# A two-layer decoder trunk on one core: the dense part and the router reordered by halves, and the experts' down rows issued by ScalarE

## The chip, the core and the metric

The kernel runs on one core of a Trainium2 chip. A core has five engines that run their own instruction streams and meet at semaphores: TensorE (PE, matmuls; its weight loads are listed as PEld), VectorE (DVE), ScalarE (ACT), GpSimd (POOL) and SyncE (SP, which here only issues DMAs). 16 DMA engines move data between HBM and SBUF. Matmuls write to eight PSUM banks. The metric is the device time of one execution in microseconds; the profiled execution also has a span, from its first to its last instruction.

## What is computed

Two identical layers (`DEPTH = 2`) over 256 tokens of width 1024, in float32. Each layer has three residual parts: token mixing (a sparse attention, a gated convolution and a gated linear recurrence, all from one input projection), cross-attention into 256 memory tokens, and a mixture of 32 experts of which each token uses two. Cut to what matters:

```python
for l in range(DEPTH):
    xn = rmsnorm(h, norm_mix[l])
    (q, kc, vc, ksl, vsl, kwn, vwn, gl, cb, cc, ch,
     hq, hf, hi, hg) = jnp.split(jnp.dot(xn, w_in[l]), IN_OFFSETS, axis=-1)
    o_nsa = nsa_attention(...)       # compressed, selected and window branches
    o_conv = short_conv(cb, cc, ch, conv_w[l])
    o_hgrn = hgrn2(hq, hf, hi, hg, ...)   # gated linear recurrence, by halves of 128 tokens
    h = h + jnp.dot(jnp.concatenate([o_nsa, o_conv, o_hgrn], axis=-1), w_out[l])
    h = h + cross_attention(rmsnorm(h, norm_cross[l]), rmsnorm(mem, norm_mem[l]), ...)
    h = h + hier_moe(rmsnorm(h, norm_ffn[l]), ...)
return rmsnorm(h, norm_final)

def hier_moe(xn, ...):
    # router: top-1 group of four, top-2 experts of eight within it
    ...
    gu = lax.ragged_dot(xs, w_gu, sizes)          # 1024 -> 2 x 512 for each expert
    g_, u_ = jnp.split(gu, 2, axis=-1)
    ys = lax.ragged_dot(jax.nn.silu(g_) * u_, w_dn, sizes)   # 512 -> 1024
    ys = ys * gate...
    return jnp.zeros_like(xf).at[tok_s].add(ys)
```

The 32 experts' weights are 402.7 MB of the 455 MB that the kernel moves, and all of them are read, whatever the tokens choose.

## The kernel before

**Stages.** A layer is a dense part (token mixing, cross-attention, router) and a loop over 16 pairs of experts (`PAIRS`). Every engine has its program written out by hand, and its order is the order of the lines in its block: `block.sync` from L368, `block.tensor` from L511, `block.scalar` from L1071, `block.gpsimd` from L1289, `block.vector` from L1392. A PSUM bank goes from use to use in the order of the table `USES` (L44): `bank_free` waits until the use before has been drained, `bank_done` and `bank_full` hand a full bank on, `bank_drained` and `wait_drained` an emptied one. So a use can wait for another one only because both have the same bank; "lv16_1" and "hg", for example, follow each other in bank 1.

**The dense part.** Weights come in 12 units of up to 2 MB into the three slots of `dense`. TensorE interleaves three kinds of work: projections ("cb", "cc", "hg", "ch", "hi", each 32 matmuls and up to 7 us long), attention groups (`scores(n)`, `turn_probs(n)`, `values(n)` for n = 0 to 7, of which 6 and 7 are the cross-attention), and the levels of the recurrence (`half_level(L)` for L = 1 to 64). For a group, VectorE takes the row maxima (`maxima`), ScalarE the exponentials (`exps`, which also drains the banks of the scores), VectorE scales the probabilities (`normalise`), TensorE transposes them, and ScalarE and VectorE each copy one of the two banks out (`keep_pT`) before `values`. A level's two banks are merged by VectorE with `level_mask`, and `level_q` prepares the next level's operand. "av" (L849) multiplies the recurrence's matrices by the values; its bank 2 is the one of `scores(5)`, first half. After cross-attention `cross_out(tt)` adds to the residual stream h, in two column halves "co0" to "co3", token half by token half; h is transposed (`turn("z", ...)`), the router's logits are computed from it (`route(tt)`, bank "rt"), and VectorE picks groups and experts in some 20 short steps, ending with the order of the pairs (`order_i`) and the number of passes.

**The expert loop.** One pair of experts has six slots of 2 MB: gate and up rows 0 to 3 (the first halves of the input rows of the two experts in 1 and 0, the second halves in 2 and 3), down rows in 4 and 5. In `pair` (L989) TensorE does gate and up on slots 0 and 1 and then on 2 and 3, gathers the tokens of the next pair, transposes the hidden rows, waits for slots 4 and 5 and does down, and combines into h. Slots 0 to 2 have a second buffer for odd pairs (`dense`, in the even ones `ring`), slot 3 has one in the second layer only (`streams`); slots 4 and 5 have one buffer each, in both layers (`expert_loaded`, `odd_apart`, L258 and L351). ScalarE applies silu to the gate halves and copies the transposed rows and part of the down results out of PSUM (L1265 to L1279).

**The order of the loads.** SyncE alone issues DMAs, and waits for a slot to be free before each of them; whatever comes behind in its program waits too. Before the loop it preloads nine slots (ten in the second layer). In the loop, `turn(t, odd, it, lead)` (L460) asks for weights as pair t-1 frees them: `small_rows`, `large_rows` and `large_other_rows` for slots 1, 0 and 2 of pair t+1, `other_rows` for slot 3 of pair t (t+1 in the second layer), `down` for slots 5 and 4 of pair t. `LEADS` (L72) says for the first 12 turns where `down` stands among them: at first last (3 or 4, the order in which TensorE frees the slots), and from step to step further ahead, until it stands before all rows of the next pair (0), as in the turns after that.

## Time and profile before

| | us |
|---|---|
| device time, median of 3 runs (lowest, highest) | 1397.89 (1397.1, 1401.44) |
| device time of the profiled execution | 1394.63 |
| span of the profiled execution | 1392.6 |
| TensorE matmul busy | 1230.2 (88% of the span) |
| TensorE weight loads busy | 731.3 |
| VectorE busy | 491.2 (35%) |
| ScalarE busy | 246.1 (18%) |
| moved by DMA | 455.28 MB, 327 GB/s on average |

The profile shows one execution. A row of a timeline has the start and length of a run of like instructions in us, the engine, the line of the kernel, the operation, what it writes and reads by the program's names, the shape and the count; in brackets stands how long the engine was idle before it and whose end released it. Many lines are those of a helper (L514 is every matmul), so instructions are told apart by tile, shape and time. A matmul in float32 is recorded as several. Rows of waits add up the idle times of an engine by what ended them: total, number, longest. Rows by stretches give for each engine the busy time and the number of instructions, then the granted TensorE clock (1 is 2.4 GHz), the busy share of the 16 DMA engines and the GB/s that they moved.

Layer 0's dense part lasts to about 252 us and its expert loop to about 698 us; layer 1's parts end at about 940 us and 1382 us.

### The profile page before, as it was taken

Reading aid. Unit: us, or ns where it says so; the run is one execution under the profiler, and the core shown is the slowest. Engines: PE = TensorE matmul, PEld = TensorE weight load, DVE = VectorE, ACT = ScalarE, POOL = GpSimd, SP = SyncE. Lnnn points to the kernel's source line nnn. Section 1 sums busy time; section 2 is a strip of 40 time slices with the busy share of each in tenths; the row PEclk is TensorE's granted clock in tenths of the full one; section 3 lists DMA queues with packets and bytes.
Section 4 is the critical chain, followed back from the end, with each engine's and each line's share of the span. In section 5 each row is a group of like instructions: output and inputs, shape, how many; then the busy total and the mean of one; then the engine's idle time right before and its main releaser. Section 6 shows DMA issues by size and latency. Waiting matters only on the chain.

```text
span 1392.6 us, 26052 instructions
## 1 busy us (share of the span) xinstructions
PE 1230.2 (88%) x10688; PEld 731.3 (53%) x10688; DVE 491.2 (35%) x1094; ACT 246.1 (18%) x569; POOL 77.0 (6%) x104
## 2 busy tenths in 40 slices
PE   7989997998898898898899898979989988898986
PEld 6867655544343354344488776654434443453433
DVE  4266525432232233222243544353223222322323
ACT  3013214111111111111110222231111111111111
POOL 0221300010000000000031112000000000000000
PEclk9999998999999999999999999979999999999999
DMA  8331339699999999999944013588999999999994
GB/s 353 120 128 62 121 120 422 252 427 429 428 428 429 429 429 428 428 428 429 415 169 156 31 61 121 237 367 345 429 428 428 429 428 429 428 427 429 428 429 172
DMA packets 33268, 455.28 MB, mean 327 GB/s; under 512 B 3776, under 2 KB 4160, under 8 KB 5312
## 3 DMA queue, kind: packets, MB, share of 16 engines
q1 hardware_dynamic: 33216, 454.59, 77.9%
q8 instruction: 32, 0.52, 0.2%
q14 instruction: 20, 0.16, 0.0%
HBM read 453.53 MB, written 1.05 MB: 326 GB/s over the span
## 4 chain that ended last, share of the span: by engine, by line
PE 56%; DMA 34%; DVE 5%; issue 2%; ACT 2%; SPq 1%; DVEq 0%; ACTq 0%
PE bank L514 54%; DMA share<-in_w_dn 17%; DMA share<-in_w_gu 14%; DMA streams<-in_w_gu 3%; PE bank L573 1%; SPq L390 1%; DVE small L1570 1%; DVE rest L1863 1%; PE bank L744 1%; DVE share L1550 1%; DMA share<-in_mem 0%; ACT streams L1115 0%; ACT ring L1184 0%; PE bank L1027 0%; DVE h L1486 0%
## 5 line engine op out<-in xcount | busy, mean ns | idle before, releaser
L514 PE MATMUL bank<-share,rest 128*32 128x512 f32 (+1 forms) x2432 | 280.3, 533 | 31.6 <-DMA share<-in_w_dn 31.6
L514 PE MATMUL bank<-dense,rest 128*32 128x256 f32 (+2 forms) x1824 | 188.2, 479 | 13.3 <-DMA share<-in_w_gu 10.4
L514 PE MATMUL bank<-ring,rest 128*32 128x256 f32 (+1 forms) x1792 | 175.9, 479 | 16.9 <-DMA share<-in_w_gu 15.1
L514 PEld LDWEIGHTS bank<-share,rest 128*32 128x32 f32 x2432 | 92.3, 114 | 135.4 <-issue 94.7
L514 PE MATMUL bank<-streams,dense 128*128 128x256 f32 (+2 forms) x928 | 153.4, 340 | 6.9 <-ACT streams L1115 4.6
L514 PE MATMUL bank<-rest 96*128 96x512 f32 (+1 forms) x288 | 122.0, 579 | 34.4 <-DVE rest L1863 34.4
L514 PEld LDWEIGHTS bank<-streams,dense 128*128 128x128 f32 (+1 forms) x928 | 132.9, 177 | 23.7 <-issue 6.2
L514 PE MATMUL bank<-rest,xhat 128*128 128x96 f32 x1088 | 142.5, 286 | 2.6 <-DVE rest L1772 2.6
L514 PEld LDWEIGHTS bank<-rest,xhat 128*128 128x128 f32 x1088 | 131.7, 198 | 18.0 <-issue 15.9
L514 PEld LDWEIGHTS bank<-dense,rest 128*32 128x32 f32 (+1 forms) x1824 | 70.6, 112 | 132.0 <-issue 99.7
L514 PEld LDWEIGHTS bank<-ring,rest 128*32 128x32 f32 x1792 | 66.5, 111 | 128.7 <-issue 96.3
L1854 DVE TENSOR_TENSOR rest<-rest,bank 64x512 f32<-64x512 f32 x64 | 35.7, 558 | 272.2 <-ACT rest L1268 245.9
L1871 DVE TENSOR_TENSOR h<-h,bank 128x512 f32<-128x512 f32 x128 | 88.1, 688 | 57.3 <-PE bank L514 57.3
L514 PEld LDWEIGHTS bank<-rest 96*128 96x128 f32 (+1 forms) x288 | 48.8, 189 | 95.9 <-issue 95.7
L1268 ACT ACTIVATE rest<-bank 64x512 f32<-64x512 f32 x32 | 18.9, 589 | 405.1 <-PE bank L514 405.1
L1815 DVE TENSOR_TENSOR rest<-bank,par 128x384 f32<-128x384 f32 x68 | 37.9, 558 | 110.1 <-PE bank L514 110.1
L1860 DVE COPY rest<-bank 64x512 f32<-64x512 f32 x32 | 22.2, 693 | 130.8 <-PE bank L514 130.8
L514 PE MATMUL bank<-dense,ring 128*32 128x128 f32 (+1 forms) x384 | 63.0, 380 | 0.0
L1274 ACT ACTIVATE rest<-bank 64x512 f32<-64x512 f32 x32 | 18.9, 591 | 205.9 <-PE bank L514 205.9
L514 PE MATMUL bank<-share 64*128 64x128 f32 (+2 forms) x448 | 41.4, 312 | 13.7 <-DVE ring L1645 7.2
L514 PE MATMUL bank<-dense,streams 128*128 128x256 f32 (+2 forms) x256 | 46.4, 341 | 5.6 <-DVE share L1550 3.5
L514 PEld LDWEIGHTS bank<-dense,streams 128*128 128x128 f32 x256 | 41.1, 195 | 10.3 <-issue 3.9
(233 smaller groups left out, 989.6 us busy)
## 6 DMA issues: line engine op xcount, KB each, us to landing
share<-in_w_dn SPq DMA_DIRECT2D x64, 2048.0 KB, 19.8
ring<-in_w_gu SPq DMA_DIRECT2D x48, 2048.0 KB, 21.4
dense<-in_w_gu SPq DMA_DIRECT2D x48, 2048.0 KB, 24.7
share<-in_w_gu SPq DMA_DIRECT2D x24, 2048.0 KB, 22.9
dense<-in_w_units SPq DMA_DIRECT2D x18, 2048.0 KB, 9.5
streams<-in_w_gu SPq DMA_DIRECT2D x8, 2048.0 KB, 27.9
dense<-in_w_units SPq DMA_DIRECT2D x4, 1024.0 KB, 5.9
dense<-in_w_units SPq DMA_DIRECT2D x2, 1184.0 KB, 5.6
```

The lines of the kernel that those rows point to most:

```text
L390: e = sp.value_load(order_i[0:1, bass.ds(pair * 2 + s % 2, 1)], min_val=0, max_val=E - 1)
L514: return pe.matmul(out_ap, lhsT=lhsT, rhs=rhs, start=start, stop=stop, skip_group_check=True)
L573: ins = pe.transpose(bk[:, d * P:(d + 1) * P], rows[:, tt, k * P:(k + 1) * P], ident)
L744: ins = pe.transpose(bk[:, c * P:(c + 1) * P], probs(n)[:, at:at + P], ident)
L1268: act.activation(sgate[UP, 0:512], banks[2][0:HD, 0:512], ACT.Silu).then_inc(edrained[2], 1)
L1274: act.activation(ys[0:HD, 0:512], banks[4][0:HD, 0:512], ACT.Copy).then_inc(edrained[4], 1)
L1550: bank_drained(V.copy_predicated(a01[:, :, half, :], bc(lvmask[:, m, :].unsqueeze(1), 4, P), bk[:, 0:512].rearrange("p (n t) -> p n t", n= ...
L1570: ins = V.tensor_reduce(att_mx[n % 2][:, v * nh:(v + 1) * nh], bk[:, 0:512].rearrange("p (h k) -> p h k", h=nh), AX, MAX)
L1815: V.tensor_tensor(xg[:, 4 * b:4 * b + 4, :], banks[b][:, 0:4 * ROWS].rearrange("p (d s) -> p d s", d=4), g, MUL).then_inc(edrained[b], 1)
L1854: V.tensor_tensor(hid[UP, c0:c1], sgate[UP, c0:c1], banks[b][UP, 0:c1 - c0], MUL).then_inc(edrained[b], 1)
L1860: V.tensor_copy(ys[0:HD, 512:1024], banks[4][UP, 0:512]).then_inc(edrained[4], 1)
L1871: V.tensor_tensor(hh, hh, banks[b][:, 0:512], ADD).then_inc(edrained[b], 1)
```

## The change

The change has two parts.

In the dense part, work is moved within the programs of three engines. On TensorE, `half_level(8)` goes behind the transposes "cmp_t", `half_level(16)`, `(32)` and `(64)` ahead of the scores that they followed, `values(4)` ahead of "av", and the second `turn("y", "cross", 1)` ahead of the second `memory_values`. On VectorE, the level-4 mask and `level_q(16)` go behind the compressed scores, the masks of levels 16, 32 and 64 ahead of the maxima that they followed, and `turned("y", ..., 1)` ahead of `maxima(6)`; ScalarE's `turned("y", ..., 1)` goes ahead of the copy of "memv". For the second token half the router's path is cut into column halves: `turn_half(j)` transposes half of h's columns when that half has been added ("co2", "co3"), `route(tt, j)` multiplies four of the eight column blocks, and ScalarE squares each half on its own; VectorE adds the two sums.

In the expert loop, `LEADS` and `down` are gone. SyncE issues gate and up rows in one order in all turns, and writes out four turns ahead of its loop instead of twelve. ScalarE issues both down rows of pair t+1 (`load_down`, slots 5 and 4) on its own DMA queue at the end of its work for pair t, after the two copies out of bank 5. No amount of work and no byte changes, but for one addition and one square more per layer.

The diff, cut to its lines (eight leading blanks left out, and `...` for what is left out):

```diff
@@ -57,7 +57,7 @@
-DVE_STEPS, POOL_STEPS = 144, 23
+DVE_STEPS, POOL_STEPS = 145, 23
@@ -68,8 +68,7 @@
 LEVELS_K = [f"kt{n}" for n in HALVES[1:] + [128]]
-STEPS_AHEAD = 12
-LEADS = [[3] * 4 + [2] * 4 + [1] * 4, [4] * 3 + [3] * 3 + [2] * 3 + [1] * 3]
+STEPS_AHEAD = 4
@@ -212,6 +211,7 @@
 mem_rs, mem_ssq = small[:, 92:94], small[:, 94:96]
+half_ssq = mem_ssq
 root_x, root_t = small[:, 172:180], small[:, 180:188]
@@ -449,52 +449,29 @@
-        def down(t, odd, it):
-            sp.wait_ge(efilled[4], it * 2 - 1)
-            alone(sp)
-            load_expert(t % PAIRS, 5, odd)
-            sp.wait_ge(efilled[5], it * 2 - 1)
-            alone(sp)
-            load_expert(t % PAIRS, 4, odd)
-        def turn(t, odd, it, lead):
-            if lead == 0:
-                if not ahead:
-                    other_rows(t, odd, it)
-                down(t, odd, it)
+        def turn(t, odd, it):
             small_rows(t, odd, it)
-            if lead == 1:
-                if not ahead:
-                    other_rows(t, odd, it)
-                down(t, odd, it)
             large_rows(t, odd, it)
-            if lead >= 2 and not ahead:
+            if not ahead:
                 other_rows(t, odd, it)
-            if lead == 2:
-                down(t, odd, it)
             large_other_rows(t, odd, it)
-            if lead == 3:
-                down(t, odd, it)
             if ahead:
                 other_rows(t, odd, it)
-            if lead == 4:
-                down(t, odd, it)
         for t in range(1, 1 + STEPS_AHEAD):
-            turn(t, t % 2 == 1, t, LEADS[l][t - 1])
+            turn(t, t % 2 == 1, t)
...
                 t, odd = i * 2 + step, step == 1
-                turn(t, odd, t, 0)
+                turn(t, odd, t)
             sp.reg_add(odd_reg, odd_reg, 2)
...
             other_rows(PAIRS - 1, True, it)
-        down(PAIRS - 1, True, it)
@@ -794,12 +771,12 @@
         two_T("cb", u6, 0, xnT)
-        half_level(8)
         wait("cmp_p")
...
         bank_done(ins, "cmp_t")
+        half_level(8)
         settled("cmp_t")
@@ -813,20 +790,20 @@
         values(0)
+        half_level(16)
         scores(2)
-        half_level(16)
         turn_probs(1)
...
         values(1)
+        half_level(32)
         scores(3)
-        half_level(32)
         turn_probs(2)
...
         values(2)
+        half_level(64)
         scores(4)
-        half_level(64)
         turn_probs(3)
@@ -845,6 +822,7 @@
+        values(4)
         settled("off_0", "hi")
@@ -853,7 +831,6 @@
         bank_done(ins, "av")
-        values(4)
         turn_probs(5)
@@ -924,10 +901,10 @@
         cross_query(0)
+        turn("y", "cross", 1)
         bank_done(memory_values(1), "memv")
...
         scores(NN)
-        turn("y", "cross", 1)
         cross_query(1)
@@ -941,18 +918,30 @@
+        def turn_half(j):
+            settled(f"co{2 + j}")
+            bk = bank_free(pe, l, f"zT{2 + j}")
+            for d in range(4):
+                k = 4 * j + d
+                ins = pe.transpose(bk[:, d * P:(d + 1) * P], h[:, 1, k * P:(k + 1) * P], ident)
+            bank_done(ins, f"zT{2 + j}")
         bk = bank_free(pe, l, "rt")
-        def route(tt):
-            settled(f"zT{2 * tt}", f"zT{2 * tt + 1}")
-            for k in range(8):
+        def route(tt, j):
+            settled(f"zT{2 * tt + j}")
+            for k in range(4 * j, 4 * j + 4):
                 ins = mm(bk[:, tt * 36:(tt + 1) * 36], xnT[:, k, tt * P:(tt + 1) * P],
...
-        route(0)
-        turn("z", "ffn", 1, h)
-        bank_done(route(1), "rt")
+        turn_half(0)
+        route(0, 0)
+        turn_half(1)
+        route(0, 1)
+        route(1, 0)
+        bank_done(route(1, 1), "rt")
@@ -1236,11 +1225,11 @@
         keep_queries(0)
+        turned("y", G_CROSS, 1)
         bk = bank_full(act, l, "memv")
...
         bank_drained(ins, "memv")
-        turned("y", G_CROSS, 1)
         exps(NN)
@@ -1249,7 +1238,12 @@
         turned("z", G_FFN, 0)
-        norm("ffn", 1)
+        for n in range(2):
+            wait_drained(act, l, f"co{2 + n}")
+            alone(act)
+            ins = act.activation(xhat[:, 1, n * 512:(n + 1) * 512], h[:, 1, n * 512:(n + 1) * 512], ACT.Square,
+                                 accum_out=half_ssq[:, n:n + 1])
+        ins.then_inc(ev("squares1_ffn"), 1)
         turned("z", G_FFN, 1)
@@ -1262,8 +1256,8 @@
         npass = act.value_load(npass_i[0:1, 0:1], min_val=1, max_val=MAXP)
-        with act.Fori(0, npass * PAIRS) as t:
-            it = t
+        def hidden(it):
             act.wait_ge(efilled[2], it + 1)
@@ -1277,6 +1271,20 @@
             ins.then_inc(edrained[5], 1)
+        def load_down(t, s):
+            e = act.value_load(order_i[0:1, bass.ds(t * 2 + s % 2, 1)], min_val=0, max_val=E - 1)
+            act.dma_start(eslot(s), w_dn[l, e]).then_inc(eloaded_of[l][s], 16)
+        last_reg = act.alloc_register(f"act_last_pair_{l}")
+        act.reg_mov(last_reg, 0)
+        with act.Fori(0, npass * PAIRS - 1) as t:
+            hidden(t)
+            load_down((t + 1) % PAIRS, 5)
+            load_down((t + 1) % PAIRS, 4)
+            act.reg_add(last_reg, last_reg, 1)
+        hidden(act.snap(last_reg, min_val=1, max_val=MAXP * PAIRS))
         n_pairs = npass * PAIRS
@@ -1632,10 +1640,6 @@
         rotate("rk", krot_b, "k", True)
-        level_mask("lv4", 3)
-        level_q(16)
         cp = cmpP.rearrange("p (g c) -> p g c", c=NCMP)
@@ -1648,6 +1652,8 @@
         done("cmp_shifted", 27)
+        level_mask("lv4", 3)
+        level_q(16)
         maxima(0)
@@ -1670,20 +1676,20 @@
         normalise(1)
+        level_mask("lv16", 5)
         maxima(2)
-        level_mask("lv16", 5)
         level_q(64)
...
         V.tensor_copy(mixT[:, 2:4, 0:P], two(banks[7][:, 0:512])[:, :, 0:P]).then_inc(ev("mix0_heads23"), 1)
+        level_mask("lv32", 6)
         maxima(3)
-        level_mask("lv32", 6)
         level_q(128)
...
         normalise(3)
+        level_mask("lv64", 7)
         maxima(4)
-        level_mask("lv64", 7)
         keep_pT(3)
@@ -1714,8 +1720,8 @@
         norm("cross", 1)
+        turned("y", G_CROSS, 1)
         maxima(NN)
-        turned("y", G_CROSS, 1)
         normalise(NN)
@@ -1728,7 +1734,9 @@
         turned("z", G_FFN, 1)
-        norm("ffn", 1)
+        wait("squares1_ffn")
+        link(V.tensor_tensor(ssq[:, 1:2], half_ssq[:, 0:1], half_ssq[:, 1:2], ADD))
+        own("rstd1_ffn", inverse_root(link, rs[:, 1:2], ssq[:, 1:2], 1.0 / D))
...
         bk = bank_full(dve, l, "rt")
```

## Rows read from the trace of the kernel before

**Rows 1.** Stretches (us, busy us and count of each engine, granted clock, DMA share, GB/s).

```profile
245.00:250.00 5.00, 4.83 (x24) 4.86 (x24) 2.84 (x16) 1.28 (x1) 0.00 (x0) 0.52 0.01 2
...
400.00:500.00 100.00, 87.44 (x842) 42.79 (x831) 26.95 (x53) 15.51 (x27) 0.00 (x0) 0.97 1.01 429
...
1060.00:1160.00 100.00, 90.30 (x860) 43.91 (x863) 30.25 (x59) 15.65 (x27) 0.00 (x0) 0.98 1.01 428
```

**Rows 2.** Timeline of PE: gate, down and combine of an undisturbed pair.

```profile
614.42 5.78 PE L514 MATMUL bank<-dense,rest 128*32 128x512 f32 x65
...
629.54 5.37 PE L514 MATMUL bank<-share,rest 128*32 128x512 f32 x64
...
635.97 3.67 PE L514 MATMUL bank<-rest 96*128 96x512 f32 x8 [1.06 <-DVE rest L1863]
```

**Rows 3.** Waits of PE in the loops (total, number, longest): layer 0, then layer 1.

```profile
PE bank L514 <- DMA share<-in_w_gu: 21.5, 8, 4.1
...
PE bank L514 <- DMA share<-in_w_dn: 21.9, 8, 4.2
```

**Rows 4.** The instructions of the down rows' tile, 640 to 700 us.

```profile
L387 SPq DMA_DIRECT2D share<-in_w_dn x2: 337/337/337, 665.0 to 666.7; - x2
...
DMA to landing us min/median/max: 18.1/21.3/23.1
```

**Rows 5.** Timeline of PE: last down and combine of layer 0; last down of layer 1.

```profile
688.26 5.37 PE L514 MATMUL bank<-share,rest 128*32 128x512 f32 x64
...
694.69 3.67 PE L514 MATMUL bank<-rest 96*128 96x512 f32 x8 [1.07 <-DVE rest L1863]
...
1372.09 5.37 PE L514 MATMUL bank<-share,rest 128*32 128x512 f32 x64
```

**Rows 6.** Timeline of SP's DMA queue late in layer 1.

```profile
1317.81 2.08 SPq L387 DMA_DIRECT2D share<-in_w_dn  x2
...
1320.86 2.74 SPq L387 DMA_DIRECT2D dense<-in_w_gu  x3
```

**Rows 7.** Page, part 6: DMA issues (KB, median us to landing).

```profile
h<-in_x SPq DMA_DIRECT2D x1, 1024.0 KB, 5.0
```

**Rows 8.** Timelines of DVE and PE around scores(0) and cb, layer 0.

```profile
87.02 1.32 DVE L1550 COPY_PREDICATED share<-lvmask,bank 128x512 f32<-128x512 uint8 x2
...
89.41 0.29 DVE L1644 TENSOR_REDUCE small<-bank 128x8 f32<-128x128 f32 x1
...
90.69 2.08 PE L514 MATMUL bank<-share 64*128 64x128 f32 x16 [3.61 <-DVE ring L1645]
...
93.53 8.44 PE L514 MATMUL bank<-streams,dense 128*128 128x256 f32 x32
```

**Rows 9.** Waits of PE for the masks, layer 0's dense part (total, number, longest).

```profile
PE bank L514 <- DVE share L1550: 3.7, 3, 1.8
```

**Rows 10.** Timeline of PE: levels 32 and 64, hi; ch of layer 1.

```profile
145.08 1.16 PE L514 MATMUL bank<-share 64*128 64x128 f32 x16
...
148.00 0.71 PE L514 MATMUL bank<-share 64*128 64x128 f32 x8 [0.74 <-DVE share L1550]
...
149.63 7.17 PE L514 MATMUL bank<-dense,streams 128*128 128x256 f32 x32 [0.91 <-ACT share L1074]
...
809.32 8.83 PE L514 MATMUL bank<-dense,streams 128*128 128x256 f32 x32 [1.76 <-DVE share L1550]
```

**Rows 11.** Timelines of PE and ACT: av and the drain of bank 4.

```profile
161.84 2.99 PE L514 MATMUL bank<-share 128*128 128x64 f32 x24 [1.74 <-ACT ring L1184]
...
162.49 0.61 ACT L1074 ACTIVATE ring<-bank 128x512 f32<-128x512 f32 x1
```

**Rows 12.** Timeline of PE: router of the two token halves, layer 0.

```profile
231.28 1.87 PE L514 MATMUL bank<-par,streams 128*128 128x36 f32 x16
...
233.15 0.92 PE bank L573 x8
...
235.44 2.98 PE L514 MATMUL bank<-par,streams 128*128 128x36 f32 x16 [1.38 <-ACT streams L1115]
```

## The prediction, made before the change was run

> **What bounds the kernel now.** I read the stretches first, then the waits of TensorE, then the timelines at the ends of the expert loops, and last the dense part wait by wait. In both expert loops the 16 DMA engines are busy all the time and move 428 to 429 GB/s, while TensorE is busy for 87 to 90 us in 100 [rows 1]: the loops run at the pace of the weights. A slot of 2,097,152 bytes takes 2,097,152 / 428.5e3 = 4.9 us, a pair of experts (six slots) 29.4 us. TensorE needs less: from the first gate matmul of a pair to the end of its combine, in a pair that waits for no weights, 614.42 to 635.97 + 3.67 = 639.64, so 25.2 us. Down starts 15.1 us into that, and down with the combine takes 10.1 us [rows 2]. The missing 4 us a pair appear as waits for gate and up rows and for down rows, at most 4.2 us each [rows 3].
>
> The end of each loop is as tight as it can be. In layer 0 the last down rows were asked for at 666.7 us and landed 21.3 us later, at 688.0 [rows 4]; the down matmuls of the last pair start at 688.26, and the combine ends at 694.69 + 3.67 = 698.4 [rows 5]. So 10.4 us lie between the last byte and the end; in layer 1 the last down starts at 1372.09 in the same way [rows 5]. This is owed to the order in which SyncE issues: late in the loop it asks for the down rows first and for the next pair's gate and up rows behind them (1317.81, then 1320.86) [rows 6], so that the weights fetched ahead are used up before the end and DMA has work while TensorE does the last two pairs. Between the preload and the first pair DMA stands still (2 GB/s between 245 and 250 us) [rows 1]; a shorter dense part therefore moves the whole loop forward.
>
> **The change part by part: the experts.** No byte and no matmul is removed. Gate and up rows now go out in the order in which TensorE frees them, in all 16 pairs, and ScalarE issues both down rows when it has drained bank 5. Down rows have one buffer each, so the rows of pair t+1 are asked for after down of pair t. ScalarE adds per pair two register loads and two DMA issues (SyncE's two took 2.08 us [rows 6]); behind them on ScalarE stands the first silu of the next pair, with the combine and the gate and up matmuls in between, which hides them. If that cover went, 2 us a pair would be the price.
>
> What matters is which weights come last. After down of pair t, TensorE is back at the next down after 25.2 - 5.4 = 19.8 us. The down rows need the request (up to 2 us), the transfer and the landing; a lone 1 MB load took 5.0 us where 2.4 us are its bytes, so 2.6 us for the landing [rows 7]. How two queues share the engines no row shows. If they share evenly, two slots take 2 x 9.8 = 19.6 us and the down rows land about 24 us after the previous down; if requests are served first come, they stand behind gate and up rows of a later pair and come no sooner. Either way TensorE stops at down for some 4 us a pair, the period stays 29.4 us, and the gate and up rows stay nearly two pairs ahead to the end. Then nothing is left to move there. When the down rows of pair 14 have landed, TensorE needs 10.1 + 15.1 + 10.1 = 35.3 us to the end of pair 15. In that time DMA has only the two down slots of pair 15 (9.8 us), and in layer 0 also slot 3, which has no second buffer there (14.7 us). Before, all but 10.4 us of such an end were filled. The loss is 35.3 - 14.7 - 10.4 = 10.2 us in layer 0 and 35.3 - 9.8 - 10.4 = 15.1 us in layer 1, together +25.3 us. Bounds: if down rows came before TensorE wants them, the gate and up rows would be late instead; in layer 1 the loss is then between 0 (down rows last) and about 10 us (slot 3 last: the second half of gate and up and the steps up to down lie behind it), in layer 0 still about 10; so from +10. Upwards, stops can slow the matmuls behind them: 2.2 us after one stop of 3.6 us (below), four such stops in the last two pairs of both layers, so to +34.
>
> **The dense part, for one layer.** *Compressed scores before the level-4 mask:* scores(0) waits 3.61 us for VectorE, which does the mask and level_q(16) from 87.02 to 89.41 before the compressed scores; moved behind, they take 2.4 us off the wait. scores(0) and cb ran slow after it (2.08 us against 1.16 for as many such matmuls, 8.44 against 7.17), 2.2 us, of which I take half as won back [rows 8, 10]. Sum -3.5 (bounds -2.4 and -4.6). Moving half_level(8) behind the transposes gains nothing: probabilities 0 still wait for its mask. *half_level(16), (32), (64) and their masks earlier:* three waits for the masks cost 3.7 us in layer 0 [rows 9]. The first two (3.0 us of it) go, but for 0.3 us in which ScalarE empties a bank. The third, 0.74 before "off", turns into another: scores(4) comes 1.16 us later, behind half_level(64) [rows 10], so its maxima, its exponentials and the drains that follow on ScalarE come later too, and "hi" waits for these drains. TensorE then stands 0.74 + 0.91 + 1.16 = 2.8 us before "hi". Net 2.7 - 1.2 = -1.5; in layer 1 also the 1.7 us by which the projection after the first wait ran slow (8.83 against 7.17) [rows 10]. *values(4) ahead of "av":* values(4) needs bank 4 drained by ScalarE, and that copy is queued behind all exponentials of group 5 and ends at 162.49 + 0.61 = 163.10; "av", now behind it, needed only their first half (161.84) [rows 11]. TensorE stands 3.1 us instead of 1.74: +1.4 at full clock, and I take +0.4 in layer 0, where the matmuls behind were slow anyway. *Second turn of cross-attention earlier:* the wait before cross_query(1) goes, but scores(6) comes later by those transposes, and the probabilities that need it come as late as before: 0. *Router by halves:* after cross_out(1) TensorE now has 0.9 us of transposes (233.15 to 234.07) and 2 x 1.87 us of router matmuls back to back and ends 4.7 us after 231.28, at 236.0, instead of 235.44 + 2.98 = 238.4 [rows 12]: -2.4. The halved squares and one addition on VectorE end at about 235, before they are wanted; without that cover they cost some 1 us. Sum: layer 0 -7.0, layer 1 -7.7, together -14.7. The two new stops of about 3 us can drop the clock; 1 us each, four of them: +4. I take -10.5; the bounds are -17.5 (clock kept everywhere) and -3 (slow matmuls after every stop, 2.2 us and more).
>
> **How two queues share: a rule beside the trace.** In this trace all weights run on one queue, so no run here shows the sharing. The Trainium skill ("DMA: Bandwidth & Descriptors", section "Queues, rings and completion order") says that each DMA engine takes turns between the queues packet by packet. By it the down rows get half the rate while gate and up rows are outstanding, which leaves the sum at +25.3 and speaks against the first rival.
>
> **The rivals.** *The down rows come early.* If they land less than 22.6 us after the previous down (a period of 28.0 us, so that 14 pairs use up the 19.6 us of gate and up rows fetched ahead), TensorE stops at gate and up again and layer 1 loses about 5 instead of 15.1: 1397.9 + 10.2 + 5 - 10.5 = 1403. For it: my 24 us is made of pieces of which two are not shown. Against it: 19.6 us are the bytes alone. *The dense part gives little.* The new stops before "hi" and before values(4) slow the matmuls behind them in both layers, and the new order does not do what it says: 1397.9 + 25.3 - 3 = 1420. For it: the stop of 3.61 us was followed by slow matmuls. Against it: of the stops of about 1.7 us only some were. *The other side: two queues move more.* If the engines, fed from two queues, moved over 2.3% more (438 GB/s from 428.5), the streams of the two layers (2 x 96 slots less the nineteen preloaded, 173 x 4.9 = 848 us) would pay for the loss left after the dense part and 0.3% more; at 3% they give 25 us: 1388, faster. Against it: one queue already keeps the engines busy at 1.01 [rows 1]. The Trainium skill ("DMA: Bandwidth & Descriptors", section "Issuing engines are not separate DMA queues") says that issuing from more engines saves only the time of issuing; the trace, with one queue, neither shows nor contradicts it.
>
> **How the numbers follow.** The profiled execution took 1394.63 us with a span of 1392.6; the median of the runs is 1397.89, 3.3 above it, and nothing in the change touches that difference, so the sum is put on the median: 1397.9 + 25.3 - 10.5 = 1412.7, I say 1413. Its own range is 1405 to 1422. Chances: this 0.63, early down rows 0.15, little from the dense part 0.13, more rate 0.05, other 0.04. The range from 1398 to 1424 leaves out the faster case, the lower part of the early one and what lies above. What a measurement of this kernel can tell from no change is about 0.3%, 4.2 us: faster is below 1393.7 (the rate case and a little of the early one: 0.08), within reaches to 1402.1 (half of the early case and the best dense saving: 0.13), slower holds the rest (0.79).
>
> **What would show it.** Right: in both loops nearly all waits of TensorE for weights are for down rows; from the start of down of pair 14 to the end of the loop it waits for none and takes 35.3 us; DMA stands idle for some us there, in layer 1 for 7 or more. The dense part ends 4 to 8 us earlier per layer, with no wait before "hg", hardly one before "ch" and longer ones before "hi" and values(4). Wrong: waits for gate and up rows late in the loops, DMA busy until 10 us before a loop's end (early down rows), or a stream above 438 GB/s.

## The result, and the profile after the change

The changed kernel takes 1415.87 us (median of 4 runs, 1413.42 to 1416.88) where the kernel before takes 1398.05 in the same session; the ratio is 1.011, with a 95% interval of 1.0094 to 1.0127. It is slower by 17.8 us. The forecast was 1413.

The two profiled executions differ by 21.1 us in their spans (1413.7 against 1392.6; the profiled execution of before lay 3.4 us below the median of its runs, that of after at its median). Divided at the first down matmul and the end of the last combine of each layer, read from TensorE's timeline:

| us | before | after | difference |
|---|---|---|---|
| start to first down of layer 0 (dense part, first gate and up) | 267.1 | 266.5 | -0.7 |
| layer 0, first down to the end of the loop | 431.2 | 442.0 | +10.7 |
| to the first down of layer 1 | 257.3 | 255.0 | -2.3 |
| layer 1, first down to the end of the loop | 426.6 | 439.9 | +13.3 |

So the loops lost 24.0 us and the dense part gave 3.0 in these two executions. First the stretches of the changed kernel (columns as in [rows 1]):

```profile
245.00:250.00 5.00, 4.10 (x22) 3.89 (x23) 1.36 (x5) 1.28 (x1) 0.00 (x0) 0.50 0.01 2
400.00:500.00 100.00, 84.96 (x824) 42.56 (x820) 25.77 (x50) 13.67 (x24) 0.00 (x0) 0.96 1.01 429
1060.00:1160.00 100.00, 87.71 (x862) 41.74 (x854) 25.38 (x52) 13.18 (x23) 0.00 (x0) 0.97 1.01 428
```

The DMA issues of its page (tile, issuing engine, count, KB, median us from issue to landing):

```profile
share<-in_w_dn ACTq DMA_DIRECT2D x60, 2048.0 KB, 13.9
ring<-in_w_gu SPq DMA_DIRECT2D x48, 2048.0 KB, 16.2
```

The rate within the loops is 428 to 429 GB/s, as on one queue [rows 1]: a second queue moved no more. What changed is which weights TensorE waits for. These are all its waits for weights in the two loops (total, number, longest), layer 0 first:

```profile
PE bank L491 <- DMA share<-in_w_dn: 37.9, 13, 5.1
...
PE bank L491 <- DMA share<-in_w_dn: 38.8, 12, 4.8
```

Before, some were for down rows and some for gate and up rows [rows 3]; now every one is for down rows. The gate and up rows are never late, which means that they are too far ahead. The price is paid at the end. TensorE's timeline shows the down matmuls of the last two pairs and the last combine, first layer 0 and then layer 1:

```profile
673.18 5.37 PE L491 MATMUL bank<-share,rest 128*32 128x512 f32 x64 [1.71 <-DMA share<-in_w_dn]
...
698.32 5.37 PE L491 MATMUL bank<-share,rest 128*32 128x512 f32 x64
704.76 3.67 PE L491 MATMUL bank<-rest 96*128 96x512 f32 x8 [1.08 <-DVE rest L1871]
...
1368.02 5.37 PE L491 MATMUL bank<-share,rest 128*32 128x512 f32 x64
...
1393.16 5.37 PE L491 MATMUL bank<-share,rest 128*32 128x512 f32 x64
1399.61 3.67 PE L491 MATMUL bank<-rest 96*128 96x512 f32 x8 [1.08 <-DVE rest L1871]
```

From the down matmuls of pair 14 to the end there is no wait for weights: 1399.61 + 3.67 - 1368.02 = 35.3 us, and 35.2 in layer 0. What the DMA engines do in that time, by stretches of layer 1:

```profile
1360.00:1365.00 5.00, 5.00 (x63) 2.93 (x55) 1.12 (x2) 0.96 (x2) 0.00 (x0) 1.00 1.02 436
1365.00:1370.00 5.00, 5.00 (x48) 3.35 (x51) 1.44 (x3) 0.49 (x1) 0.00 (x0) 1.00 0.18 75
1370.00:1375.00 5.00, 3.92 (x50) 1.63 (x43) 1.54 (x3) 1.33 (x3) 0.00 (x0) 1.00 0.00 0
1375.00:1380.00 5.00, 5.00 (x28) 1.79 (x30) 3.08 (x5) 0.00 (x0) 0.00 (x0) 1.00 0.96 341
1380.00:1385.00 5.00, 5.00 (x68) 1.98 (x64) 0.55 (x3) 0.00 (x0) 0.00 (x0) 1.00 1.01 433
1385.00:1390.00 5.00, 5.00 (x65) 2.88 (x58) 1.12 (x2) 0.96 (x2) 0.00 (x0) 1.00 0.22 75
```

The last two columns tell it: by 1367 the engines have nothing left to move, stand still until 1375 while TensorE works at full pace, move the two down slots of pair 15 until 1386, and move no more weights to the end of the loop at 1403.3 (only the gain row of the last norm comes, at about 1390). TensorE is busy here but for the 1.1 us before each combine, and yet this is where the time is lost: it does work that could have been done while the weights streamed.

How long the down rows take shows the sharing of the queues. In layer 1's loop (18 slots asked for between 1050 and 1300 us), and then for the last pair, which has the engines to itself (1370 to 1387 us):

```profile
DMA to landing us min/median/max: 9.8/15.0/22.5
...
DMA to landing us min/median/max: 7.8/9.7/11.6
```

Alone, the two slots have landed 7.8 and 11.6 us after their issue; with gate and up rows on the other queue the first of a pair takes 9.8 to 13.9 us and the second 16.0 to 22.5. From the first issue of a pair to its second landing it is 22.9 us in the median. This is near the even sharing that the forecast took (19.6 us for the bytes and 2.6 for the landing). It agrees with the rule of the Trainium skill ("DMA: Bandwidth & Descriptors", section "Queues, rings and completion order") that an engine takes turns between queues.

### The profile page after: what moved, and what is told of

It is laid out like the page before. It is cut to its first block, busy times and chain, and to the rows that moved or that the text cites. A ratio compares the mean times of both kernels' runs of the same rounds, so it can differ in the third digit from the quotient of the medians.

```text
span 1413.7 us, 26111 instructions
## 1 busy us (share of the span) xinstructions
PE 1238.0 (88%) x10688; PEld 736.7 (52%) x10688; DVE 487.8 (35%) x1096; ACT 243.7 (17%) x572; POOL 77.3 (5%) x104
## 4 chain that ended last, share of the span: by engine, by line
PE 51%; DMA 37%; DVE 5%; ACT 2%; ACTq 2%; issue 2%; SPq 0%; DVEq 0%
PE bank L491 49%; DMA share<-in_w_dn 37%; ACTq L1277 1%; ACTq L1278 1%; PE bank L721 1%; DVE small L1578 1%; PE bank L550 1%; ACT ring L1173 1%; ACT rest L1271 1%; DMA share<-in_mem 0%; DVE rest L1871 0%; DVE h L1494 0%; ACT streams L1173 0%; ACT rest L1173 0%; PE bank L499 0%
## 5 line engine op out<-in xcount | busy, mean ns | idle before, releaser
L491 PE MATMUL bank<-share,rest 128*32 128x512 f32 (+1 forms) x2432 | 287.1, 555 | 76.8 <-DMA share<-in_w_dn 76.8
L491 PEld LDWEIGHTS bank<-share,rest 128*32 128x32 f32 x2432 | 95.8, 118 | 194.4 <-issue 137.6
L491 PE MATMUL bank<-dense,rest 128*32 128x256 f32 (+2 forms) x1824 | 183.0, 473 | 1.8 <-DVE rest L1729 1.8
L491 PE MATMUL bank<-ring,rest 128*32 128x256 f32 (+1 forms) x1792 | 169.8, 475 | 1.8 <-issue 1.8
L1823 DVE TENSOR_TENSOR rest<-bank,par 128x384 f32<-128x384 f32 x68 | 37.9, 558 | 110.1 <-PE bank L491 110.1
## 6 DMA issues: line engine op xcount, KB each, us to landing
share<-in_w_dn ACTq DMA_DIRECT2D x60, 2048.0 KB, 13.9
```

What stands on the lines that cost most here:

```text
L491: return pe.matmul(out_ap, lhsT=lhsT, rhs=rhs, start=start, stop=stop, skip_group_check=True)
L1823: V.tensor_tensor(xg[:, 4 * b:4 * b + 4, :], banks[b][:, 0:4 * ROWS].rearrange("p (d s) -> p d s", d=4), g, MUL).then_inc(edrained[b], 1)
```

## The experiments

All kernels ran beside the kernel before, whose median was 1399.09 us with E1 to E4, 1397.79 with E5 to E8 and 1399.89 with E9 to E11; single runs of it lay between 1391.9 and 1405.9.

**E1: the dense part alone.** After's dense part; SyncE, `LEADS` and ScalarE's loop as before.

```diff
 # against the changed kernel
-STEPS_AHEAD = 4
+STEPS_AHEAD = 12
+LEADS = [[3] * 4 + [2] * 4 + [1] * 4, [4] * 3 + [3] * 3 + [2] * 3 + [1] * 3]
...
-                    load_down((t + 1) % PAIRS, 5)
-                    load_down((t + 1) % PAIRS, 4)
```

> The change's dense part with the expert loop of the kernel before (one queue, SyncE's order with LEADS). Theory (the loops lose, the dense part gains a little): both loops take the same as before, 431.2 us in layer 0 and 426.6 us in layer 1 from the first down matmul to the end of the last combine, against 442.0 and 439.9 in the changed kernel; the dense part gives what the changed kernel's trace shows, 0.7 us in layer 0 and 2.3 in layer 1, up to the 6 us that the difference of the medians leaves: 1392 to 1395 us. Rival 1 (the dense edits give their full forecast of 10.5 us and the loops lost less than I say): 1387.5 us. Rival 2 (the new stops of 3 us take back everything that the edits save): 1398 us, no change.

Measured: 1386.06 us, ratio 0.9908 (0.9885 to 0.9930). The loops took 431.2 and 426.6 us, to a tenth as before. In number this is rival 1 (1387.5) and not the theory (1392 to 1395), but the loops lost nothing here, as the theory has it. So the dense part alone is worth more than the traces of the result showed. Its time differs from execution to execution: the profiled one of this kernel was its slowest, 1393.44, the other six 1384.5 to 1386.9.

**E2: the loop alone.** The dense part of before; the loop of after.

```diff
 # against the kernel before
-                down(PAIRS - 1, True, it)
...
+                    load_down((t + 1) % PAIRS, 5)
+                    load_down((t + 1) % PAIRS, 4)
```

> The dense part of the kernel before with the changed expert loop (down rows on ScalarE's queue, SyncE's rows in one order). Theory: the loops lose 10.7 us in layer 0 and 13.3 us in layer 1 as in the changed kernel, all of it behind the down matmuls of pair 14: 1422 us, no wait for gate and up rows. Rival (the loss comes from the dense part's end, which starts the loops at another clock): the loops take what they took before, 1398 to 1404 us.

Measured: 1420.09 us, ratio 1.0163 (1.0130 to 1.0196); the loops took 443.2 and 439.8 us, 25.1 more than before, and all waits for weights were for down rows (38.6 and 37.9 us). The loss belongs to the loop.

**E3: one queue, but in order.** Is it the second queue, or the order that came with it? The kernel before, with `LEADS` 3 in layer 0 and 4 in layer 1 in all turns.

```diff
-LEADS = [[3] * 4 + [2] * 4 + [1] * 4, [4] * 3 + [3] * 3 + [2] * 3 + [1] * 3]
+LEADS = [[3] * 12, [4] * 12]
...
-                        turn(t, odd, t, 0)
+                        turn(t, odd, t, LEADS[l][-1])
```

> The kernel before with one number changed: in all turns SyncE asks for the down rows last (LEADS 3 in layer 0, 4 in layer 1), in the order in which TensorE frees the slots; still one queue. Theory (what costs is the order, since gate and up rows stay two pairs ahead to the end): every pair from 3 on waits some 4 us at down and none at gate and up, the last 35.3 us of a loop hold only two or three slots of transfer, and the loops are longer by about 10.5 us and 13 to 15 us: 1421 to 1424 us, like the loop on two queues. Rival (what costs is the second queue, its sharing of the engines or its late issue): one queue in any order keeps the loops within 3 us of before, 1398 to 1401 us.

Measured: 1425.12 us, ratio 1.0183 (1.0150 to 1.0215). The loops took 441.9 and 442.9 us; the waits for weights, layer 0 and layer 1:

```profile
PE bank L514 <- DMA share<-in_w_dn: 38.7, 13, 4.9
...
PE bank L514 <- DMA share<-in_w_dn: 39.1, 13, 4.2
```

One queue in the order in which TensorE frees the slots has the same waits and loses as much as E2 or some us more. So the order is enough to lose it; `LEADS`, which the change took out, was what kept the end of the loop full.

**E7: two queues with the old order.** The other way round: ScalarE issues the down rows as in the changed kernel (that part of the edit is left out here), and SyncE keeps its old places and only waits there.

```diff
 # against the kernel before
                 def down(t, odd, it):
-                    sp.wait_ge(efilled[4], it * 2 - 1)
-                    alone(sp)
-                    load_expert(t % PAIRS, 5, odd)
                     sp.wait_ge(efilled[5], it * 2 - 1)
                     alone(sp)
-                    load_expert(t % PAIRS, 4, odd)
```

> The kernel before, with the down rows on ScalarE's queue as in the changed kernel, while SyncE keeps the old order: where it used to issue down rows it now only waits for the down matmuls of the pair before, and then goes on with gate and up rows. Theory (on two queues the order of asking does not set the order of landing: late in the loop the down rows share the engines with the gate and up rows that were asked for right after them, so they come late, and SyncE has asked for nothing further meanwhile): waits at down in nearly all pairs, idle DMA within the loops, and slower than before by 20 to 77 us: 1420 to 1475 us. Rival (the order of asking is all that counts): both loops as before, 1399 to 1405 us.

Measured: 1449.17 us, ratio 1.0386 (1.0346 to 1.0427): 51.4 us slower than before, nearly thrice the loss of the change. The loops took 452.9 and 456.6 us. TensorE's waits for weights in layer 0:

```profile
PE bank L510 <- DMA share<-in_w_dn: 48.9, 14, 5.1
```

Two stretches of the same loop:

```profile
262.00:460.00 198.00, 169.33 (x1620) 83.33 (x1616) 57.49 (x105) 28.51 (x49) 3.60 (x1) 0.97 1.00 420
460.00:722.00 262.00, 224.67 (x2142) 111.06 (x2135) 68.21 (x133) 36.55 (x65) 0.00 (x0) 0.96 0.95 396
```

In the later part of the loop the DMA engines are no longer full (396 GB/s), since SyncE holds gate and up rows back until the pair before is done, and still the down rows come late, because the rows that SyncE asks for at the same moment share the engines with them: of two slots asked for at 572.7 us, one on each queue, the down rows landed 12.3 us later and the gate and up rows 12.2. On one queue the order of asking is the order of landing: in the kernel before and in E3 all 192 slots of expert weights land in the order of their issue. On two it is not: in the changed kernel a slot of down rows of pair 14 of layer 1, asked for at 1349.1 us, landed at 1362.6, ahead of gate and up rows that had been asked for at 1338.8 and landed at 1363.7. So the old order on SyncE does not bring back the old end of the loop once the down rows have a queue of their own; other orders on two queues were not run.

**E4: `values(4)` behind "av" again.** On the kernel of E1:

```diff
-                values(4)
                 settled("off_0", "hi")
                 bk = bank_free(pe, l, "av")
...
                 bank_done(ins, "av")
+                values(4)
```

> As the dense part alone on the old loop, but values(4) goes back behind av. Theory (the stop of 3.0 us before values(4) slows the matmuls behind it): av takes 3 us again instead of 4.7 to 5.4, the stop before it is 1.7 us, and the kernel is 2 us (layer 0) and 4.5 us (layer 1) faster than the dense part alone: 1386 to 1389 us. Rival (my forecast for this move, +0.4 and +1.4 us): 2 us faster than the dense part alone, 1390 to 1393 us.

Measured: 1383.93 us, ratio 0.9890 (0.9867 to 0.9913); 2.1 us less than E1, 2.9 less than E1 and E11 taken together (1386.8, median of 12 runs). The theory had 6.5 us, the rival 2: the gain is the rival's, and the runs of the two kernels overlap. TensorE's timeline in the changed kernel, then in both layers of E4:

```profile
158.86 1.09 PE L491 MATMUL bank<-ring,share 128*64 128x128 f32 x16 [3.04 <-ACT ring L1063]
159.89 4.72 PE L491 MATMUL bank<-share 128*128 128x64 f32 x24
```

```profile
157.75 2.86 PE L515 MATMUL bank<-share 128*128 128x64 f32 x24 [1.74 <-ACT ring L1197]
...
839.96 5.16 PE L515 MATMUL bank<-share 128*128 128x64 f32 x24 [1.74 <-ACT ring L1197]
```

The stretch from 160 to 164 us, again the changed kernel and E4 (the last three columns are granted clock, DMA share, GB/s):

```profile
160.00:164.00 4.00, 4.00 (x23) 4.00 (x23) 0.06 (x1) 0.00 (x0) 0.00 (x0) 0.58 1.01 426
```

```profile
160.00:164.00 4.00, 4.00 (x34) 3.03 (x34) 2.63 (x13) 1.47 (x3) 0.00 (x0) 1.00 1.01 426
```

Behind the stop of 3.04 us "av" takes 4.72 us at a granted clock of 0.58, most of the time at 1.2 GHz; behind one of 1.74 us it takes 2.86 at 2.4 GHz. That is layer 0; in layer 1 of E4 it took 5.16 us behind the same stop of 1.74 us, so the shorter stop does not always spare it.

**E6: level 64 back as well.** On E4:

```diff
-                half_level(64)
                 scores(4)
+                half_level(64)
...
-                level_mask("lv64", 7)
                 maxima(4)
+                level_mask("lv64", 7)
```

> As e4 (the dense part on the old loop, values(4) behind av), and half_level(64) with its mask goes back behind scores(4) too, so that hi is no longer behind a stop of 3.4 us. Theory (a stop of about 3 us halves the clock, one of under 1.8 us mostly doesn't): the projection hi takes 7.2 us instead of 8.75 to 10.05, and the stop of 3.4 us gives way to two waits of 0.7 and 0.9 us; 3 us less in layer 0 and 4 in layer 1: 1376 to 1379 us. Rival (only the waits change, the slow matmuls come with any stop): 1.7 us a layer, 1380 to 1382 us.

Measured: 1380.29 us, ratio 0.9870 (0.9845 to 0.9896), 3.6 us less than E4, or 2.3 when each is set against the kernel before of its own session (17.5 and 15.2 us less): a gain of the size of the rival's. And its trace goes against the theory's reason. The stop of 3.4 us before "hi" is gone, but in this execution "hi" is as slow as with it, in both layers (layer 0 here):

```profile
141.77 8.86 PE L515 MATMUL bank<-dense,streams 128*128 128x256 f32 x32 [0.91 <-ACT share L1087]
155.67 4.98 PE L515 MATMUL bank<-share 128*128 128x64 f32 x24 [1.74 <-ACT ring L1197]
```

Counted over all profiles of this study: "hi" behind a stop of 3.4 us was slow (8.7 to 10.2 us) in 10 of 10 cases, "av" after the stop of 3.05 us (4.7 to 5.4 us) in 8 of 8. "hi" behind a stop of 0.9 to 1.2 us was slow in 8 of 16 (7.17 or 8.8 us, nothing between), "av" behind one of 1.74 us in 7 of 18 (4.4 to 5.2 us). So behind a long stop the matmuls were slow every time, behind a short one in somewhat under half of the cases. That this is why executions of one kernel differ, by up to 13 us in one session, is not shown, but the granted clock over a whole run fits it: the fastest run of E9 (1375.18 us) had 0.968 and its slowest (1385.27) 0.959; for the kernel before beside it, it was 0.963 at 1392.66 and 0.955 at 1405.85.

**E8: the compressed scores first, alone.**

```diff
 # against the kernel before, VectorE
-                level_mask("lv4", 3)
-                level_q(16)
                 cp = cmpP.rearrange("p (g c) -> p g c", c=NCMP)
...
                 done("cmp_shifted", 27)
+                level_mask("lv4", 3)
+                level_q(16)
```

> The kernel before with one edit: VectorE does the compressed scores ahead of the level-4 mask and level_q(16). Theory (forecast 3.5 us a layer; the changed kernel's trace shows 3.4 and 3.0 to the end of cb): the wait before scores(0) falls from 3.6 to 1.3 us; 1392 to 1393 us against 1399. Rival (only the wait is won, and the matmuls behind it stay slow): 2.4 us a layer, 1394 us; or the masks, now later, hold up level 8 or 16: 1397 us or more.

Measured: 1392.26 us, ratio 0.9961 (0.9940 to 0.9981), 5.5 us less than before. The row that answers to [rows 8]:

```profile
87.80 1.85 PE L514 MATMUL bank<-share 64*128 64x128 f32 x16 [1.27 <-DVE ring L1641]
...
90.40 7.67 PE L514 MATMUL bank<-streams,dense 128*128 128x256 f32 x32
```

The wait is 1.27 us instead of 3.61, and the matmuls behind it are part of the way back to full clock (1.85 and 7.67 against 2.08 and 8.44), as the forecast assumed; in layer 1 they took 1.16 and 8.38 against 2.08 and 7.93. The gain of 5.5 us lies between the rival's 4.8 and the 7.0 of the forecast, and its interval (2.7 to 8.4 us) holds both.

**E9: the turn of cross-attention back too.** On E6:

```diff
-                turn("y", "cross", 1)
                 bank_done(memory_values(1), "memv")
                 settled("cq0")
                 scores(NN)
+                turn("y", "cross", 1)
```

(and `turned("y", G_CROSS, 1)` likewise on ScalarE and VectorE)

> As e6 (the dense part on the old loop, values(4) and level 64 back), and the second turn of cross-attention goes back to its old place on TensorE, ScalarE and VectorE. The traces of the changed kernel show 30.4 us from the last output projection to the transposes before the router in both layers, the kernel before 29.7. Theory (that move costs 0.7 us a layer, where I had forecast 0): 1.4 us less than e6, 1378.5 to 1379.5 us. Rival (the 0.7 us come from the other edits in this stretch): no change, 1380 us, or up to 1 us more.

Measured: 1379.58 us, ratio 0.9862 (0.9834 to 0.9891), 0.7 us less than E6, which the runs (1375 to 1385 us) can't tell from nothing. The trace can: from the first cross-attention matmuls to the transposes before the router E9 takes 218.54 - 190.30 = 28.24 us, as before; E6 and the changed kernel take 28.96 in both layers.

```profile
190.30 3.62 PE L515 MATMUL bank<-ring 128*128 128x256 f32 x16
...
218.54 1.09 PE L574 MATMUL bank<-cst,h 128*128 128x128 f32 x8
```

With E6 this is the fastest version of the study: 20 us below the kernel before and 35 below the changed one.

**E5, E10 and E11: do the parts add up?** E5 is the changed kernel again, E10 the changed kernel with the edits of E4 and E6 undone (its loop is the changed one), E11 is E1 again.

> The changed kernel, unaltered, beside the others on one chip. The dense part alone gave 13.0 us (1386.1 against 1399.1), the loop alone cost 21.0 (1420.1), which adds up to 1407; the changed kernel had taken 1415.9. Theory (the two parts do not touch each other; the dense part's time differs from execution to execution with the clock after its stops, and the few runs of the changed kernel fell on the long side): 1407 to 1413 us here. Rival (a third effect of 9 us that appears only with both parts): 1415 to 1417 us again.

Measured: 1413.81 us, ratio 1.0112 (1.0087 to 1.0137), between theory and rival; loops 441.9 and 439.9 us.

> The changed kernel with values(4) and half_level(64) back in their old places; the loop is the changed one. Theory (the two parts add up: the loops cost 24 us, this dense part gives 17): 1380.3 + 24 = 1404 us, both loops 442 and 440 us. Rival (with the new loop the dense part gives less, as the changed kernel's 1414 against 1386 + 22 to 24 suggested): 1408 to 1412 us.

Measured: 1401.55 us, ratio 1.0013 (0.9997 to 1.0029), no difference from before: the better dense part just pays for the loop. It is nearer to the theory (1404) than to the rival; the loops took 441.9 and 441.4 us. It is 21.3 us above E6, which has the same dense part (19.2 when each is set against the kernel before of its session), as E2 was 21.0 above before.

> The dense part alone once more, for a second profile of it: the profiled execution of e1 (1393.4 us) was 7 us above the median of its runs (1386.1). Theory (the dense part's time differs by where the clock falls): the same loops, 431 and 426.6 us, and 5 us or more less in the dense parts than in the profile of e1; median 1385 to 1388 us. Rival: 1393 us is the usual time, and the loops differ instead.

Measured: 1390.01 us, ratio 0.9931 (0.9903 to 0.9958); the profiled execution lay at the median and had the same loops (431.6 and 427.0 us), with the dense part of layer 1 2.9 us shorter than in E1. The loops are as the theory says and refute the rival, but the median lies above its 1385 to 1388 us, and the dense parts are 4.2 us shorter in all, not 5 or more. The sum falls short by 3 to 7 us: before, less 12 (E1 and E11), plus 21 to 25 for the loop, gives 1407 to 1411, and the changed kernel took 1414.3 (median of its 10 runs). The rest is as large as the differences between executions of one kernel, and no run here settles it.

## Why the prediction was right, point by point

**The loops.** Forecast +10.2 and +15.1, measured +10.7 and +13.3. The mechanism holds in each of its steps: waits at down alone, gate and up rows ahead to the end, 35.3 us without a wait for weights, DMA idle in them. The term that was too large is the loss of layer 1, by 1.8. The last landing lay where I had it: the last down rows of the kernel before were asked for at 1351.8 us and landed 20.0 us later, at 1371.8, just ahead of the last down (1372.09, which did not wait [rows 5]), 10.4 us before the end at 1382.2. But I had taken the DMA engines to be full up to a landing, and they were not. The rows below show the last down rows of the kernel before and its stretches around their landing, and behind them two stretches of the changed kernel. Before, 1.35 MB are moved from 1366 to 1372, of which 0.52 are the gain row of the last norm, asked for at 1367.6. The other 0.83 MB are 1.9 us at the full rate, so on average the engines were through with the weights at about 1367.9, 3.9 us before the last landing. In the changed kernel 0.38 MB are moved from 1365 on, so they were through at about 1365.9, 2.1 us before the down rows of pair 14 landed at 1368.0. By this estimate 1.8 us of what the forecast counted as a new loss were lost before the change already. Why the engines finished less evenly there is not shown.

```profile
L387 SPq DMA_DIRECT2D share<-in_w_dn x2: 337/338/338, 1350.1 to 1351.8; - x2
...
DMA to landing us min/median/max: 16.8/18.4/20.0
...
1366.00:1367.00 1.00, 1.00 (x25) 0.75 (x20) 0.53 (x1) 0.43 (x1) 0.00 (x0) 1.00 0.88 377
1367.00:1368.00 1.00, 1.00 (x17) 0.59 (x9) 0.18 (x2) 0.38 (x1) 0.00 (x0) 1.00 0.70 295
1368.00:1369.00 1.00, 1.00 (x12) 1.00 (x10) 0.41 (x1) 0.00 (x0) 0.00 (x0) 1.00 0.59 160
1369.00:1370.00 1.00, 1.00 (x13) 0.82 (x11) 0.49 (x1) 0.00 (x0) 0.00 (x0) 1.00 0.89 336
1370.00:1371.00 1.00, 1.00 (x12) 0.93 (x10) 0.07 (x1) 0.49 (x1) 0.00 (x0) 1.00 0.38 148
1371.00:1372.00 1.00, 1.00 (x11) 0.99 (x9) 0.00 (x0) 0.00 (x0) 0.00 (x0) 1.00 0.08 33
...
1365.00:1366.00 1.00, 1.00 (x12) 0.81 (x11) 0.56 (x1) 0.00 (x0) 0.00 (x0) 1.00 0.62 262
1366.00:1367.00 1.00, 1.00 (x11) 0.94 (x9) 0.00 (x0) 0.49 (x1) 0.00 (x0) 1.00 0.27 115
```

**The rivals on the queues.** Down rows early: no; there was no wait for gate and up rows. More rate on two queues: no, 428 to 429 GB/s within the loops of the changed kernel, as before, and the stretches of E7 had less. The Trainium skill ("DMA: Bandwidth & Descriptors", section "Issuing engines are not separate DMA queues") says that issuing from several engines saves only the time of issuing, and the trace agrees.

**The dense part.** Forecast -10.5 for both layers; measured -12 alone (E1, E11), -8 in the changed kernel (1414.3 less 24.0 for the loops, against 1398), and -3.0 between the two profiled executions. By edit, from the two timelines, layer 0 and layer 1:

| edit | forecast, one layer | in the trace, layer 0 | layer 1 |
|---|---|---|---|
| compressed scores first, to the end of "cb" | -3.5 | -3.4 | -3.0 |
| levels 16, 32, 64 earlier, to the start of "hi" | -1.5 (layer 1 -3.2) | -2.4 | -4.3 |
| "hi" itself, behind the longer stop | +1 for the clock | +1.6 | +2.9 |
| `values(4)` ahead of "av", to the transposes behind | +0.4, +1.4, and +1 each for the clock | +2.3 | +5.4 |
| turn of cross-attention | 0 | +0.7 | +0.7 |
| router by halves | -2.4 | -2.7 | -3.3 |

The rows of the changed kernel behind the third and the last line, "hi" of layer 1 and the router of layer 0:

```profile
840.87 10.05 PE L491 MATMUL bank<-dense,streams 128*128 128x256 f32 x32 [3.40 <-ACT share L1063]
...
230.63 0.60 PE L927 MATMUL bank<-cst,h 128*128 128x128 f32 x4
231.07 0.98 PE L491 MATMUL bank<-par,streams 128*128 128x36 f32 x8
231.88 0.64 PE L927 MATMUL bank<-cst,h 128*128 128x128 f32 x4
232.35 2.77 PE L491 MATMUL bank<-par,streams 128*128 128x36 f32 x24
```

The stop before "hi" is 3.4 us, not 2.8, and what it costs the matmuls behind was put too low in layer 1, 1 us where 2.9 were lost; the same holds for `values(4)`. The second edit and the router gained more than forecast, by some 1 us a layer and by 0.3 and 0.9 us, which made up only a part. The rows add up to -3.9 us in layer 0 and -1.6 in layer 1, where the forecast's own terms for both come to -10.7. In layer 0 another 2.6 us were lost again between the router and the first down: the last gather and the first gate matmuls took 7.12 and 7.14 us instead of 5.98 and 5.75, at a granted clock of 0.50 from 250 to 252 us where the kernel before had 1.00. So in this pair of executions the sign that the dense part ends 4 to 8 us earlier per layer failed: the first gate matmuls came 2.1 and 2.3 us earlier. That the two new stops are the bad part of the dense edits agrees with E4 and E6, which together win 4.4 to 5.7 us by undoing them; the forecast for both (the order, 1.8 and 2.4, and 4 for the clock) was 8.2. They win less than this trace would suggest, since the matmuls are at times slow behind the shorter stops too. The gains of levels 16 and 32 and of the router are read from traces; no run has them alone.

One step failed in kind: the turn of cross-attention. I argued that what the probabilities need comes as late as before. It doesn't: the wait of 1.38 us before `cross_query(1)` is gone, but two others stand in its place, 0.56 and 1.31 us, and 0.7 us a layer are lost.

That the total came within 3 us is in part luck. The loops were put 1.3 us too high, and the dense part's -10.5 lies between -3.0 and -12, as the executions fall.

## What to carry to other kernels

In a loop that is bound by its weights, count at its end: from the last landing to the last instruction nothing is hidden, so the loads that are needed last must be asked for so that everything fetched ahead is used up by then. Giving a stream of loads its own queue frees the issuing engine, but takes the order of landing out of the program's hands, and brings no bandwidth where one queue fills the engines. And of a reordering that removes waits, undo the pieces that gather the small stops into a long one; here that was worth some 4 to 6 us of 1400.

## What the runs showed of the hardware that was not expected

On two queues, holding back one of them did not speed up the other: in E7 the engines fell to 396 GB/s and the down rows were still late (48.9 us of waits in 14 pairs). TensorE's matmuls were slow behind a stop of 0.9 to 1.2 us (with one of 0.7 us 1.6 to 1.9 us ahead of it) in 8 of 16 cases and behind 1.74 us in 7 of 18, with the same stop in front; behind 3 us and more they were slow in 18 of 18. The granted clock shows it: 0.57 from 142 to 146 us in E6, where "hi" took 8.86 us, and 1.00 from 150 to 154 in the kernel before, where it took 7.17. This kernel has no single time: E9's runs, with no edit between them, lie between 1375 and 1385 us.
